# Turning the probabilities of the prompt units by transpose, after scaling them in place

## The chip, the cores and the metric

The kernel runs on one core of a Trainium2 chip. The metric is the device time of one launch in microseconds (us). It was measured in three runs; the median is what a change is compared with. Work is spread over TensorE (PE in the profile, its weight loads PEld), VectorE (DVE), ScalarE (ACT), GpSimd (POOL, which here issues DMAs) and SyncE (SP, which issues the others).

## The reference

The program is one inference step of a two-layer decoder. A prompt of 512 tokens and a sample group of 8 sequences of 8 tokens (each with 2048 cached positions in 16 pages) share the weights. Layer 0 runs two attention mixers side by side, A (top-k selected keys, softmax) and B (stick-breaking weights); layer 1 runs C, a differential attention. Each layer then has a squared-ReLU MLP. Everything is float32. What matters here is how probabilities become outputs.

```python
# mixer A, per query block
s = jnp.einsum('btgrd,btkgd->btgrk', qg, k_sel) * dh ** -0.5
s = jnp.where(valid[:, :, None, None, :], s, -jnp.inf)
p = jax.nn.softmax(s, axis=-1)
o = jnp.einsum('btgrk,btkgd->btgrd', p, v_sel)
...
# mixer C
s = jnp.where(causal, s, -jnp.inf)
p = jax.nn.softmax(s, axis=-1)
p = p[:, 0] - lam * p[:, 1]
o = jnp.einsum('bgrts,bsge->btgre', p, v.astype(f32))
```

## The kernel before, in words

Activations lie transposed (features on partitions, 576 tokens along the free axis). The dense parts stream weight blocks from HBM through a ring and are TensorE work almost alone; they are not touched. Between them stand two attention stages, written out by hand in steps: each engine has one in-order list of instructions, and semaphores tie the lists together.

A *prompt unit* is one block of 128 queries of one pair of heads (layer 0) or one head with its two halves (layer 1) against w = 128, 256, 384 or 512 keys; `i` = 0 to 3 is the block and w = (i + 1) * 128. Layer 0 has 32 units: t = 0 to 15 belong to A, 16 to 31 to B. Layer 1 has 32 units n. Two buffers alternate (`u`). In step t the engines work on several units at once:

- PE: `q_scores(t)` puts the scores into PSUM (L905); `q_turn(t - 2, r)` turns the probabilities of the unit two steps back, block by block of 128x128 (L929 for A, L932 for B), one round for both heads if i is 0 or 1, otherwise a round for each head; `q_sums(t - 2)` multiplies by the values (L943).
- DVE: `q_out(t - 3)`, then `q_mix(t - 1)` (L2209 reciprocal of the sum, L2212 the factors), then `q_max(t)` (L2200 mask and copy out of PSUM into `sp_ab`, L2203 maximum). L2200 of unit t has to wait until unit t - 2 has been turned, as both use one buffer. In steps 1 to 3 it also runs `chosen` (L2175 to L2185), the masks of selected keys.
- ACT: `q_turn_out` (L1590, L1593) copies the turned blocks out of PSUM, `q_exp` (L1555) is the exponential with its row sum.

Layer 1 is alike: `p_turn` (L1177), `p_scores` (L1167), `p_sums` (L1187) on PE, `p_max` (L2469, L2471) then `p_mix(n - 1)` (L2477 to L2483) on DVE, `p_exp` (L1708) and `p_turn_out` (L1717) on ACT.

Between these, the same steps carry the sample group: `keys_a` and `keys_b` (L969, L974, L984; in layer 1 `c_keys`, L1208) against cached keys, transposes of the sample's probabilities (L998; L1218), and `values` (L1024, L1027; L1234). The cached pages arrive through a ring of 4 slots (layer 0, four pages of 320 KB a slot) or 5 slots (layer 1, four pages of 256 KB), loaded in turn by the SP and the POOL queue. A slot is loaded again when PE has finished with it.

The product that turns a block in the kernel before is an ordinary float32 product of the block with a diagonal matrix of row factors (`dg_a`, `dg_c`), so that it scales and turns at once. TensorE records two instructions for each such product.

Of the kernel before, what the change touches and what calls it, by code (L numbers as in the profile page):

```python
# [16 lines left out]
ALU = mybir.AluOpType  # L17
# [4 lines left out]
P = 128  # L22
# [5 lines left out]
T = SEQ + NS  # L28
# [10 lines left out]
KPAD = KEYS + P  # L39
# [96 lines left out]
def trunk(nc, x_t, weights, w_v_ab, gains, subln, lambdas, const, pages, kidx, kv_ab, kv_c,  # L136
          y_t, ak_t, ik_t, bk_t, v_ab, ck_t, v_c):
    with ExitStack() as ctx:
        def sb(name, width, dt=F32):
            return ctx.enter_context(nc.sbuf_tensor(name, [P, width], dt))  # L140
# [6 lines left out]
        C = {n: cst[:, COFF[n]:COFF[n] + w] for n, w in CONST}  # L147
        gain = sb("gain", 64)
        small = sb("small", 64)
# [13 lines left out]
        def area(start, width):  # L163
            return arena[:, start:start + width]
# [5 lines left out]
        RNG0 = 23528  # L170
# [21 lines left out]
        N_I = IQ + 4  # L192
# [8 lines left out]
        tr0 = per0 + IW + PW  # L201
# [5 lines left out]
        trc = vc0 + 5 * 512  # L207
# [16 lines left out]
        ps = [ps_all[:, i * 1024:(i + 1) * 1024] for i in range(4)]  # L224
# [54 lines left out]
        st_p = small[:, 32:48].rearrange("p (r x) -> p r x", r=2)  # L279
        sp_ab = wr0[:, 0:2048].rearrange("p (r x) -> p r x", r=2)  # L280
# [4 lines left out]
        logs_done = sem("logs_done")  # L285

        sp_c = area(trc + 9216, 2048).rearrange("p (r x) -> p r x", r=2)
        dg_c = area(trc + 9216 + 2048, 256).rearrange("p (r x) -> p r x", r=2)
        tp_c = area(trc + 9216 + 2304, 1024).rearrange("p (r x) -> p r x", r=2)
        st_c = small[:, 32:48].rearrange("p (r x) -> p r x", r=2)  # L290
        mx_c = small[:, 48:64].rearrange("p (r x) -> p r x", r=2)
# [3 lines left out]
        def unit_ab(t):  # L295

            body, (r, i) = t % 16 // 8, UNITS_OF["C"][t % 8]
            c = 2 * body + r
            if t < UNITS_A:
                return AQ + c, AK, 0, c, i, t % 2, (i + 1) * P  # L300
            return BQ + c, BK + c, P + c * P, 4 + c, i, t % 2, (i + 1) * P

        def heads_turned(t):

            return [(0, 1)] if unit_ab(t)[4] <= 1 else [(0,), (1,)]

        def rounds_to(t):

            return sum(len(heads_turned(x)) for x in range(t))
# [7 lines left out]
        def unit_c(n):  # L317

            r, i = UNITS_OF["C"][n % 8]
            return n // 8, 2 * (n // 8) + r, i, n % 2, (i + 1) * P  # L320
# [13 lines left out]
        pt_a = norm0[:, 0:KPAD]  # L334
        pt_b = area(0, KPAD)
        om = area(KPAD, 384)
        dg_a = [area(KPAD + 384, 256), area(tr0 + 3 * KPAD + 640, 256)]
        assert KPAD + 640 <= N_I * T
        qz0 = area(tr0 + 3 * KPAD, 640)
        assert tr0 + 3 * KPAD + 896 <= RNG0  # L340
        qz_a = qz0[:, 0:128].rearrange("p (e x) -> p e x", e=2)
        qz_b = qz0[:, 128:384].rearrange("p (e x) -> p e x", e=2)
        sel_e = qz0[:, 384:640].rearrange("p (h e x) -> p h e x", h=2, e=2)
# [224 lines left out]
        def _(pe):  # L568
# [293 lines left out]
            for n, (t, lo, at, w) in enumerate(parts):  # L862
                for s in range(2):
                    for p in range(NB // 2):
                        mm = pe.matmul(t[32 * p:32 * p + 32, lo:lo + w], wz[:, 2 * p + s], relu8[2 * p + s][:, at:at + w],
                                       start=(s == 0), stop=(s == 1))
# [47 lines left out]
            def q_turn(t, r):  # L914

                qc_, kc_, vc_, oc_, i, u, w = unit_ab(t)
                if r >= len(heads_turned(t)):
                    return
                if r == 0:
                    pe.wait_ge(ph["soft"], t + 1)  # L920
                if t:
                    pe.wait_ge(ph["turn_out"], rounds_to(t) + r)
                elif r:
                    pe.wait_ge(ph["turn_out"], r)
                for n, s in enumerate(heads_turned(t)[r]):
                    for j in range(i + 1):
                        out = ps[1][:, n * w + j * P:n * w + (j + 1) * P]
                        if t < UNITS_A:
                            mm = pe.matmul(out, sp_ab[:, u, s * 512 + j * P:s * 512 + (j + 1) * P], dg_a[u][:, s * P:(s + 1) * P],  # L929
                                           start=True, stop=True)  # L930
                        else:
                            mm = pe.transpose(out, qk[:, AQ + 2 * u + s, j * P:(j + 1) * P], C["ident"])  # L932
                mm.then_inc(ph["turned"], 1)
# [107 lines left out]
            for t in range(STEPS_AB):  # L1041
                p, q = t // 8, t % 8
                if t < UNITS_AB:
                    q_scores(t)
                if 2 <= t < UNITS_AB + 2:
                    q_turn(t - 2, 0)
                if q == 1 and p >= 2:
                    pick(p - 2)
                if q < 5 and p:
                    turn_a(p - 1, q)  # L1050
                if q < 5 and p < 4:
                    keys_a(p, q)
                if 2 <= t < UNITS_AB + 2:
                    q_turn(t - 2, 1)
                if q < 5 and p:
                    turn_b(p - 1, q)
                if q < 5 and p < 4:
                    keys_b(p, q)
                if p:
                    for g in ({4: (0,), 5: (1,), 6: (2,), 7: (3, 4)} if p < 4 else {2: (0,), 3: (1,), 4: (2,), 5: (3, 4)}).get(q, ()):  # L1060
                        values(p - 1, g)
                if 2 <= t < UNITS_AB + 2:
                    q_sums(t - 2)
# [94 lines left out]
            cph, sm = PH["C"], SM["c"]  # L1158
# [11 lines left out]
            def p_turn(n):  # L1170

                body, chunk, i, u, w = unit_c(n)
                pe.wait_ge(cph["soft"], n + 1)
                if n:
                    pe.wait_ge(cph["turn_out"], n)
                for j in range(i + 1):
                    mm = pe.matmul(ps[1][:, j * P:(j + 1) * P], sp_c[:, u, j * P:(j + 1) * P], dg_c[:, u], start=True, stop=True)  # L1177
                mm.then_inc(cph["turned"], 1)

            def p_sums(n):  # L1180
# [72 lines left out]
            for n in range(STEPS_C):  # L1253
                b, quarter = n // 4, n % 4
                if 2 <= n < UNITS_C + 2:
                    p_turn(n - 2)
# [525 lines left out]
        def _(dve):  # L1782
# [422 lines left out]
            def q_mix(t):  # L2205

                *_, i, u, w = unit_ab(t)
                dve.wait_ge(ph["exp"], t + 1)
                dve.reciprocal(st_p[:, u, 4:6], st_p[:, u, 2:4])  # L2209
                dve.drain()  # L2210
                for s in range(2):
                    op = dve.tensor_scalar(dg_a[u][:, s * P:(s + 1) * P], C["ident"], st_p[:, u, 4 + s:5 + s], None, ALU.mult)  # L2212
                op.then_inc(ph["soft"], 1)

            def q_copy(t):
# [104 lines left out]
            for t in range(STEPS_AB):  # L2320
                p, q = t // 8, t % 8
                if 3 <= t < UNITS_AB + 3:
                    q_out(t - 3)
                if 1 <= t <= UNITS_A:
                    q_mix(t - 1)
# [136 lines left out]
            cph, sm = PH["C"], SM["c"]  # L2462
# [10 lines left out]
            def p_mix(n):  # L2473

                body, chunk, i, u, w = unit_c(n)
                dve.wait_ge(cph["exp"], n + 1)
                dve.reciprocal(st_c[:, u, 4:6], st_c[:, u, 2:4])  # L2477
                dve.drain()
                dve.scalar_tensor_tensor(st_c[:, u, 6:7], st_c[:, u, 5:6], small[:, 3:4], st_c[:, u, 2:3], ALU.mult, ALU.mult)
                dve.tensor_scalar(dg_c[:, u], C["ident"], st_c[:, u, 4:5], None, ALU.mult)  # L2480
                dve.drain()
                z0, z1 = (sp_c[:, u, s * 512:s * 512 + w] for s in range(2))
                dve.scalar_tensor_tensor(z0, z1, st_c[:, u, 6:7], z0, ALU.mult, ALU.add).then_inc(cph["soft"], 1)  # L2483

            def p_out(n):
                body, chunk, i, u, w = unit_c(n)
# [55 lines left out]
            for n in range(STEPS_C):  # L2542
# [9 lines left out]
                if 1 <= n < UNITS_C + 1:  # L2552
                    p_mix(n - 1)
# [24 lines left out]
            z = hs[:, :, SEQ:T]  # L2578
# [80 lines left out]
```

## Time and profile before

| what | value |
|---|---|
| median of 3 runs | 1925.36 us (1925.31, 1925.36, 1935.9) |
| span of the profiled execution | 1924.2 us |
| PE busy in the span | 1783.5 us (93%) |
| DVE, ACT, POOL busy | 1050.2, 445.3, 270.5 us |
| attention of layer 0 | about 262 to 552 us of the span |
| attention of layer 1 | about 1200 to 1399 us |
| MB moved by DMA | 265.01 |

The profiled execution's time is given as its span, from the first to the last instruction; the median of the runs lies 1.2 us above it. The chain of waits goes back from the last instruction to whatever released each step, and shows what the end hung on. The granted clock of TensorE is 1.0 at 2.4 GHz and 0.5 at 1.2 GHz. A DMA share near 1 means that all 16 DMA engines of the core were at work.

### The profile page before, as it was taken

Reading aid. Unit: us, or ns where it says so; the run is one execution under the profiler, and the core shown is the slowest. Engines: PE = TensorE matmul, PEld = TensorE weight load, DVE = VectorE, ACT = ScalarE, POOL = GpSimd, SP = SyncE. Lnnn points to the kernel's source line nnn. Section 1 sums busy time; section 2 is a strip of 40 time slices with the busy share of each in tenths; the row PEclk is TensorE's granted clock in tenths of the full one; section 3 lists DMA queues with packets and bytes.
Section 4 is the critical chain, followed back from the end, with each engine's and each line's share of the span. In section 5 each row is a group of like instructions: output and inputs, shape, how many; then the busy total and the mean of one; then the engine's idle time right before and its main releaser. Section 6 shows DMA issues by size and latency. Waiting matters only on the chain.

```text
span 1924.2 us, 31256 instructions
## 1 busy us (share of the span) xinstructions
PE 1783.5 (93%) x10762; PEld 1300.3 (68%) x10762; DVE 1050.2 (55%) x2102; ACT 445.3 (23%) x847; POOL 270.5 (14%) x486
## 2 busy tenths in 40 slices
PE   7899977898789999999999999898899999999997
PEld 5466734554566777777777677455576777777775
DVE  2579986768702655653222766677614655552324
ACT  2311125556602211010000300444514110100001
POOL 3001411222210000000000010344200000000000
PEclk9999998999999999999999999899999999999998
DMA  5331163978752112222222233899611121212222
GB/s 180 116 130 65 49 221 130 368 279 304 295 176 66 66 66 88 70 84 80 74 87 71 84 111 131 302 386 385 248 53 57 66 88 66 88 66 88 71 83 71
DMA packets 97168, 265.01 MB, mean 138 GB/s; under 512 B 13761, under 2 KB 22210, under 8 KB 96514
## 3 DMA queue, kind: packets, MB, share of 16 engines
q0 software_dynamic: 47136, 169.90, 25.2%
q1 hardware_dynamic: 45602, 86.73, 12.9%
q10 hardware_dynamic: 4288, 6.51, 1.0%
q8 instruction: 86, 1.41, 0.3%
q14 instruction: 56, 0.46, 0.1%
HBM read 255.27 MB, written 7.82 MB: 137 GB/s over the span
## 4 chain that ended last, share of the span: by engine, by line
PE 69%; DVE 15%; ACT 3%; issue 3%; DMA 3%; DVEq 3%; ACTq 2%; SPq 0%; POOLq 0%; POOL 0%
PE ps L673 43%; PE ps L603 5%; DVE arena L2104 5%; PE ps L1093 4%; PE ps L618 3%; DMA arena<-in_kv_c 2%; PE ps L984 1%; PE ps L1208 1%; DMA arena<-in_kv_ab 1%; ACTq L429 1%; DVE xs L1818 1%; PE ps L929 1%; DVE arena L1816 1%; PE ps L1167 1%; ACTq L428 1%
## 5 line engine op out<-in xcount | busy, mean ns | idle before, releaser
L673 PE MATMUL ps<-arena,wring 128*128 128x288 f32 x1248 | 318.0, 406 | 0.0
L673 PE MATMUL ps<-arena 128*128 128x288 f32 x1216 | 310.6, 406 | 0.0
L673 PEld LDWEIGHTS ps<-arena,wring 128*128 128x128 f32 x1248 | 237.1, 190 | 65.5
L673 PEld LDWEIGHTS ps<-arena 128*128 128x128 f32 x1216 | 231.0, 190 | 63.8
L519 POOL DMA_DIRECT2D wring<-in_weights x174 | 92.7, 533 | 1156.0 <-PE ps L673 741.2
L603 PE MATMUL ps<-hs,wring 128*128 128x288 f32 x960 | 236.9, 408 | 5.8 <-DVE hs L1786 2.6
L603 PEld LDWEIGHTS ps<-hs,wring 128*128 128x128 f32 x960 | 182.8, 191 | 58.4 <-issue 7.9
L673 PE MATMUL ps<-hs,wring 128*128 128x288 f32 x736 | 188.6, 406 | 0.0
L673 PEld LDWEIGHTS ps<-hs,wring 128*128 128x128 f32 x736 | 139.8, 190 | 38.6
L443 POOL DMA_DIRECT2D arena<-in_kv_ab x128 | 68.9, 538 | 292.8 <-PE ps L984 160.3
L1850 DVE TENSOR_TENSOR arena<-wring 128x512 f32<-128x512 f32 x60 | 41.2, 687 | 111.1 <-PE ps L673 110.8
L618 PE MATMUL ps<-hs,wring 128*128 128x288 f32 x320 | 85.1, 422 | 11.2 <-ACT hs L1337 11.2
L2104 DVE TENSOR_SCALAR_CACHE_REDUCE arena<-arena,isel 128x1088 f32<-128x1088 f32 (+1 forms) x124 | 91.3, 793 | 4.6 <-issue 2.1
L1401 ACT ACTIVATE arena<-ps 128x288 f32<-128x288 f32 x30 | 12.3, 411 | 338.7 <-PE ps L673 338.7
L474 POOL DMA_DIRECT2D arena<-in_kv_c x128 | 68.9, 538 | 121.0 <-PE ps L1208 57.7
L618 PEld LDWEIGHTS ps<-hs,wring 128*128 128x128 f32 x320 | 62.2, 197 | 32.9 <-ACT hs L1337 14.4
L1860 DVE TENSOR_TENSOR arena<-wring,arena 128x512 f32<-128x512 f32 x60 | 41.2, 687 | 74.8 <-PE ps L673 74.5
L1416 ACT ACTIVATE arena<-ps 128x288 f32<-128x288 f32 x8 | 3.3, 411 | 301.8 <-PE ps L673 301.8
L1893 DVE TENSOR_TENSOR arena<-arena,ps 128x288 f32<-128x288 f32 x30 | 13.6, 454 | 97.4 <-PE ps L673 97.4
L673 PE MATMUL ps<-hs,arena 128*128 128x288 f32 x240 | 63.1, 406 | 0.0
L1881 DVE SCALAR_TENSOR_TENSOR arena<-arena,norm 128x1152 f32<-128x1152 f32 x32 | 43.1, 1358 | 31.7 <-ACT arena L1401 24.7
L673 PEld LDWEIGHTS ps<-hs,arena 128*128 128x128 f32 x240 | 45.6, 190 | 12.6
(348 smaller groups left out, 2535.2 us busy)
## 6 DMA issues: line engine op xcount, KB each, us to landing
wring<-in_weights POOLq DMA_DIRECT2D x178, 512.0 KB, 4.1
arena<-in_kv_ab SPq DMA_DIRECT2D x128, 320.0 KB, 5.3
arena<-in_kv_ab POOLq DMA_DIRECT2D x128, 320.0 KB, 6.5
arena<-in_kv_c SPq DMA_DIRECT2D x128, 256.0 KB, 7.9
arena<-in_kv_c POOLq DMA_DIRECT2D x128, 256.0 KB, 6.2
arena<-in_w_v_ab SPq DMA_DIRECT2D x1, 2560.0 KB, 10.3
xs<-in_x_t SPq DMA_DIRECT2D x4, 576.0 KB, 6.8
out_y_t<-xs SPq DMA_DIRECT2D x8, 288.0 KB, 2.3
```

The costliest lines, as they stand in the source:

```text
L428: page = eng.value_load(ptab[0:1, t:t + 1], min_val=0, max_val=n_phys - 1)
L443: eng.dma_start(kv_ring[:, slot, pp * width:(pp + 1) * width], source[v, ds(page, 1)].rearrange("o p x -> (o p) x")).then_inc(kv_landed[sl ...
L474: eng.dma_start(kvc_ring[:, n % KVC, pp * 512:(pp + 1) * 512], kv_c[v, ds(page, 1)].rearrange("o p x -> (o p) x")).then_inc(kvc_landed[n % ...
L519: pool.dma_start(wring[:, slot], src.rearrange("p (k m) -> p k m", k=KD)).then_inc(w_landed[slot], 16)
L603: mm = pe.matmul(out[:, h * 512:h * 512 + TH], wring[:, slot, k], inp[:, b * KD + k, h * TH:(h + 1) * TH], start=(b == 0 and k == 0), stop ...
L618: mm = pe.matmul(ps[o % 2][:, h * 512:h * 512 + TH], wring[:, slot, k], thalf(inp[:, b * KD + k], h), start=(b == 0 and k == 0), stop=(b = ...
L673: mm = pe.matmul(banks[:, which], w[:, k], y[:, k], start=(start and k == 0), stop=(stop and k == 3))
L1093: mm = pe.matmul(banks[:, which], w[:, k], y[:, k], start=(k == 0), stop=(k == 3))
L1850: dve.tensor_tensor(s_1, second[:, 0:4], second[:, 4:8], ALU.add).then_inc(w_sums, 1)
L1860: dve.tensor_tensor(s_4, wring[:, g % RING, 4:8], s_2, ALU.subtract).then_inc(w_sums, 1)
L1881: dve.scalar_tensor_tensor(u, u, 0.0, rstd[:, 0:T].unsqueeze(1).broadcast_to([P, 2, T]), ALU.max, ALU.mult).then_inc(scaled, 1)
L2104: dve.tensor_scalar(junk[j], flip[j], held.bitcast(F32)[:, j:j + 1], None, ALU.is_ge, ALU.add, accum_out=cnt[:, j:j + 1])
```

## The change

In layer 0 the row factors are no longer written into a diagonal matrix. VectorE multiplies the probabilities in place by the factor of their row, and TensorE turns them by a transpose against the identity. In layer 1 the second half's probabilities are multiplied in place by its factor and by minus lambda, the first half's by its factor and added, and the result is transposed. The diagonal buffers are gone. Waits, rounds and the order of the lists stay as they were.

```diff
@@ PE, q_turn
                         if t < UNITS_A:
-                            mm = pe.matmul(out, sp_ab[:, u, s * 512 + j * P:s * 512 + (j + 1) * P], dg_a[u][:, s * P:(s + 1) * P],
-                                           start=True, stop=True)
+                            mm = pe.transpose(out, sp_ab[:, u, s * 512 + j * P:s * 512 + (j + 1) * P], C["ident"])
@@ PE, p_turn
-                    mm = pe.matmul(ps[1][:, j * P:(j + 1) * P], sp_c[:, u, j * P:(j + 1) * P], dg_c[:, u], start=True, stop=True)
+                    mm = pe.transpose(ps[1][:, j * P:(j + 1) * P], sp_c[:, u, j * P:(j + 1) * P], C["ident"])
@@ DVE, q_mix
                 for s in range(2):
-                    op = dve.tensor_scalar(dg_a[u][:, s * P:(s + 1) * P], C["ident"], st_p[:, u, 4 + s:5 + s], None, ALU.mult)
+                    z = sp_ab[:, u, s * 512:s * 512 + w]
+                    op = dve.tensor_scalar(z, z, st_p[:, u, 4 + s:5 + s], None, ALU.mult)
                 op.then_inc(ph["soft"], 1)
@@ DVE, p_mix
-                dve.scalar_tensor_tensor(st_c[:, u, 6:7], st_c[:, u, 5:6], small[:, 3:4], st_c[:, u, 2:3], ALU.mult, ALU.mult)
-                dve.tensor_scalar(dg_c[:, u], C["ident"], st_c[:, u, 4:5], None, ALU.mult)
-                dve.drain()
                 z0, z1 = (sp_c[:, u, s * 512:s * 512 + w] for s in range(2))
-                dve.scalar_tensor_tensor(z0, z1, st_c[:, u, 6:7], z0, ALU.mult, ALU.add).then_inc(cph["soft"], 1)
+                dve.tensor_scalar(z1, z1, st_c[:, u, 5:6], small[:, 3:4], ALU.mult, ALU.mult)
+                dve.drain()
+                dve.scalar_tensor_tensor(z0, z0, st_c[:, u, 4:5], z1, ALU.mult, ALU.add).then_inc(cph["soft"], 1)
```

On PE, in steps 7 and 8 of layer 0, before (L905 are scores, L929 the turns, L943 the value products, L998 the sample's transposes, L969 and L974 the sample's products with keys):

```order
L929 MATMUL ps<-arena,wring 128x128 x4
L943 MATMUL ps<-wring,arena 64x128 x4
L905 MATMUL ps<-arena 128x128 x2
L929 MATMUL ps<-arena,wring 128x128 x3
L998 MATMUL ps<-cst,arena 128x128 x4
L969 MATMUL ps<-arena 128x512
L974 MATMUL ps<-arena 32x512 x4
L929 MATMUL ps<-arena,wring 128x128 x3
```

and the same place of the changed kernel (its numbers of lines are two or three lower):

```order
L927 MATMUL ps<-cst,wring 128x128 x4
L940 MATMUL ps<-wring,arena 64x128 x4
L903 MATMUL ps<-arena 128x128 x2
L927 MATMUL ps<-cst,wring 128x128 x3
L995 MATMUL ps<-cst,arena 128x128 x4
L966 MATMUL ps<-arena 128x512
L971 MATMUL ps<-arena 32x512 x4
L927 MATMUL ps<-cst,wring 128x128 x3
```

Nothing moves: the same number of turns stands in the same places, with the identity (`cst`) as second operand.

On DVE, in step 2 of layer 1, before (L2469 and L2471 are `p_max`, L2507 a maximum of the sample):

```order
L2469 TENSOR_TENSOR ps<-ps,cst 128x2x128
L2471 TENSOR_REDUCE small<-ps 128x2
L2477 RECIPROCAL small<-small 128x2
L2479 SCALAR_TENSOR_TENSOR small<-small 128x1
L2480 TENSOR_SCALAR arena<-cst,small 128x128
L2483 SCALAR_TENSOR_TENSOR arena<-arena,small 128x256
L2507 TENSOR_REDUCE small<-arena 128x1 x2
```

and now:

```order
L2467 TENSOR_TENSOR ps<-ps,cst 128x2x128
L2469 TENSOR_REDUCE small<-ps 128x2
L2475 RECIPROCAL small<-small 128x2
L2478 TENSOR_SCALAR arena<-arena,small 128x256
L2480 SCALAR_TENSOR_TENSOR arena<-arena,small 128x256
L2504 TENSOR_REDUCE small<-arena 128x1 x2
```

One instruction of each unit is gone and the remaining first one grows from 128 to w columns; nothing changes place.

## Rows read from the trace of the kernel before

**Rows 1.** The page: the chain that ended last, by engine

```profile
PE 69%; DVE 15%; ACT 3%; issue 3%; DMA 3%; DVEq 3%; ACTq 2%; SPq 0%; POOLq 0%; POOL 0%
```

**Rows 2.** Windows: length, PE, PEld, DVE, ACT, POOL busy, PEclk, DMA share, GB/s

```profile
262.00:395.00 133.00, 111.10 (x1140) 64.26 (x1140) 93.25 (x204) 62.56 (x132) 28.04 (x52) 0.92 0.72 260
393.00:545.00 152.00, 122.99 (x1804) 78.11 (x1804) 108.28 (x171) 88.90 (x131) 38.69 (x72) 0.93 0.82 294
1205.00:1385.00 180.00, 157.42 (x1917) 101.42 (x1905) 132.31 (x358) 88.78 (x221) 62.39 (x116) 0.96 0.96 348
```

**Rows 3.** Groups by line and form: count, busy us, mean ns, idle before

```profile
L929 PE MATMUL ps<-arena,wring 128*128 128x128 f32 x160 | 26.9, 313 | 4.0 <-ACT wring L1593 4.0
L1177 PE MATMUL ps<-arena 128*128 128x128 f32 x160 | 25.7, 294 | 6.8 <-DVE arena L2483 6.8
...
L932 PE MATMUL ps<-cst,arena 128*128 128x128 f32 x80 | 13.8, 288 | 12.9 <-ACT arena L1579 6.6 <-ACT wring L1593 6.3
```

**Rows 4.** Timeline of PE: start, us, instructions, idle before with its releaser

```profile
312.82 2.07 PE L929 MATMUL ps<-arena,wring 128*128 128x128 f32 x8
...
318.80 1.06 PE L998 MATMUL ps<-cst,arena 128*128 128x128 f32 x4
...
330.24 1.16 PE L929 MATMUL ps<-arena,wring 128*128 128x128 f32 x8
331.23 0.60 PE L998 MATMUL ps<-cst,arena 128*128 128x128 f32 x4
```

**Rows 5.** The chain of waits by line: from 262, 292, 322, 380 and 1205 us

```profile
by line: DVE wring L2200 11.0%; DVE small L2203 11.0%; DVEq L2180 8.7%; issue 7.0%; DVE small L2265 6.9%; DVE arena L2181 6.2%; DVEq L2264 6.0%; DVE arena L2183 5.6%; DVE arena L2176 5.3%; DVEq L2177 5.2%; DVE arena L2212 4.8%; ACT wring L1
by line: PE ps L929 41.1%; PE ps L943 14.0%; issue 11.0%; PE ps L905 10.5%; ACT wring L1593 9.9%; DVE wring L2200 6.3%; DVE small L2203 6.2%; PE ps L984 5.3%; DVEq L2202 0.4%; ACT arena L1623 0.4%; DVEq L2198 0.2%; ACTq L1587 0.2%
by line: PE ps L929 22.9%; PE ps L984 19.9%; PE ps L905 9.2%; PE ps L943 9.2%; PE ps L998 8.9%; PE ps L974 7.7%; PE ps L1027 7.4%; PE ps L969 6.6%; ACT wring L1593 4.1%; PE ps L1024 2.6%; PE ps L1012 1.9%; issue 0.4%
by line: PE ps L929 22.1%; PE ps L974 15.8%; PE ps L984 14.3%; DVE wring L2221 8.8%; PE ps L998 8.2%; PE ps L969 6.6%; PE ps L943 6.2%; ACTq L1569 5.7%; PE ps L911 4.9%; PE ps L905 4.9%; PE ps L1038 3.4%; issue 3.3%; PE ps L1036 1.3%; DVEq 
by line: PE ps L1167 23.0%; PE ps L1177 20.6%; DVE small L2471 18.0%; PE ps L1208 8.2%; DVE arena L2483 7.0%; ACT arena L1708 6.4%; DVE ps L2469 5.4%; issue 4.0%; ACT arena L1727 3.1%; DVEq L2481 2.9%; DVE small L2479 2.7%; DVEq L2478 0.9%;
```

The five stretches are 262 to 292, 292 to 303, 322 to 361, 380 to 393 and 1205 to 1221 us.

**Rows 6.** The chain of waits, pieces: start us, us, what

```profile
273.66 0.48 DVE arena L2212 x2
...
314.64 0.31 DVE arena L2212 x2
...
368.43 11.16 DMA arena<-in_kv_ab
...
1376.94 0.89 PE ps L1177 x8
```

**Rows 7.** Windows of TensorE's clock and of the DMAs, columns as in rows 2

```profile
310.00:320.00 10.00, 8.50 (x35) 6.14 (x36) 9.67 (x12) 3.56 (x10) 0.00 (x0) 0.50 0.00 0
...
330.00:360.00 30.00, 29.26 (x342) 17.14 (x340) 17.99 (x40) 16.58 (x35) 8.61 (x16) 1.00 0.96 346
...
361.00:380.00 19.00, 16.41 (x332) 12.27 (x328) 16.52 (x33) 10.08 (x19) 6.46 (x12) 1.00 1.03 390
...
1220.00:1230.00 10.00, 9.58 (x65) 4.25 (x63) 5.94 (x18) 4.71 (x16) 2.68 (x5) 0.77 0.51 171
...
1228.00:1370.00 142.00, 126.57 (x1653) 82.27 (x1649) 109.82 (x299) 69.53 (x181) 55.36 (x103) 1.00 1.04 381
```

**Rows 8.** Groups of DVE by line and form, columns as in rows 3

```profile
L2212 DVE TENSOR_SCALAR arena<-cst,small 128x128 f32<-128x128 f32 x32 | 7.8, 287 | 1.2
...
L2135 DVE TENSOR_SCALAR arena<-arena 128x512 f32<-128x512 f32 x1 | 0.5, 481 | 0.0
...
L2480 DVE TENSOR_SCALAR arena<-cst,small 128x128 f32<-128x128 f32 x32 | 9.1, 283 | 0.0
L2479 DVE SCALAR_TENSOR_TENSOR small<-small 128x1 f32<-128x1 f32 x32 | 7.0, 219 | 2.7 <-issue 0.4
...
L2483 DVE SCALAR_TENSOR_TENSOR arena<-arena,small 128x512 f32<-128x512 f32 x8 | 6.0, 751 | 1.7 <-issue 1.3
```

More of the change, by code:

```diff
@@ L287, in trunk @@
         sp_c = area(trc + 9216, 2048).rearrange("p (r x) -> p r x", r=2)
-        dg_c = area(trc + 9216 + 2048, 256).rearrange("p (r x) -> p r x", r=2)
         tp_c = area(trc + 9216 + 2304, 1024).rearrange("p (r x) -> p r x", r=2)
@@ L336, in trunk @@
         om = area(KPAD, 384)
-        dg_a = [area(KPAD + 384, 256), area(tr0 + 3 * KPAD + 640, 256)]
-        assert KPAD + 640 <= N_I * T
+        assert KPAD + 384 <= N_I * T
         qz0 = area(tr0 + 3 * KPAD, 640)
-        assert tr0 + 3 * KPAD + 896 <= RNG0
+        assert tr0 + 3 * KPAD + 640 <= RNG0
         qz_a = qz0[:, 0:128].rearrange("p (e x) -> p e x", e=2)
@@ L2478, in p_mix @@
                 dve.drain()
-                dve.scalar_tensor_tensor(st_c[:, u, 6:7], st_c[:, u, 5:6], small[:, 3:4], st_c[:, u, 2:3], ALU.mult, ALU.mult)
-                dve.tensor_scalar(dg_c[:, u], C["ident"], st_c[:, u, 4:5], None, ALU.mult)
+                z0, z1 = (sp_c[:, u, s * 512:s * 512 + w] for s in range(2))
+                dve.tensor_scalar(z1, z1, st_c[:, u, 5:6], small[:, 3:4], ALU.mult, ALU.mult)
                 dve.drain()
-                z0, z1 = (sp_c[:, u, s * 512:s * 512 + w] for s in range(2))
-                dve.scalar_tensor_tensor(z0, z1, st_c[:, u, 6:7], z0, ALU.mult, ALU.add).then_inc(cph["soft"], 1)
+                dve.scalar_tensor_tensor(z0, z0, st_c[:, u, 4:5], z1, ALU.mult, ALU.add).then_inc(cph["soft"], 1)
             def p_out(n):
```

## Prediction

> **What bounds the kernel now.** I read the chain of waits first. It lies on PE for 69% of the span and on DVE for 15% [rows 1]; most of PE's part is the dense layers, which the change doesn't touch. What it touches lies in three stretches of the windows: the products of mixer A in layer 0 (262 to 395 us), the rest of that stage (393 to 545 us, no edit), and layer 1's attention (1205 to 1385 us). PE is busy for 111 of 133 us in the first and 157 of 180 us in the third, while the DMA share is 0.72 and 0.96 [rows 2]. So I look at which of PE, DVE and DMA the chain follows, piece by piece.
>
> From 262 to 292 us the chain is DVE alone: its masks, maxima and factors follow one another [rows 5]. From 292 to 303 us it is mostly PE, 41.1% of it the turns. From 303 to 322 us it is DVE again, which works on the sample's scan; the turns are not what is late, but the factors are in the chain there [rows 6]. From 322 to 361 us it is PE almost alone, 22.9% turns [rows 5]. From 361 to 380 us it is the page transfers: one of 11.16 us in the chain [rows 6], with the DMA share at 1.03 and 390 GB/s [rows 7]. From 380 to 393 us PE and DVE, 22.1% turns. In layer 1 the chain follows turns, scores and DVE up to about 1221 us, 20.6% of it turns [rows 5]; from 1228 to 1370 us the DMA share is 1.04 at 381 GB/s throughout [rows 7]. That stretch can hardly be shortened by any engine. After 1370 us engines set the pace again.
>
> **The change, part by part. PE.** L929 and L1177 have 160 records each, two for each product, so 80 blocks a layer; L932, which turns B's units by transpose, has 80 records [rows 3] for the same 80 blocks of 16 units. So a transpose is one record. A turn of four blocks takes 1.16 us as products (x8) and 0.60 us as transposes (L998 x4) at the full clock: 0.56 us or 48% less. At half clock it is 2.07 against 1.06 us, 49% less [rows 4]. The records' starts give about 0.14 us a block, so 160 x 0.14 = 22.4 us of PE time go in all. On the path only these count:
>
> - 292 to 303 us: 41.1% of 11 = 4.5 us of turns in the chain [rows 5], of which 48% go: 2.2 us.
> - 322 to 361 us: 22.9% of 39 = 8.9 us, so 4.3 us. But this stretch ends in the transfers of 361 to 380 us, which run at their ceiling. They come earlier only as far as the DMAs idled before. From 330 to 360 us the share is 0.96 against 1.03 [rows 7]: 30 x 0.07 = 2.1 us of idle time, and about 0.5 us from turns ahead of the first slot freed. I take 2.6 us; bounds 0.5 and 4.3.
> - 380 to 393 us: 22.1% of 13 = 2.9 us, 1.4 us less.
> - 1205 to 1221 us: 20.6% of 16 = 3.3 us, 1.6 us less. These steps lead to the first slots freed for sequence 1: in 1220 to 1230 us the DMA share is still 0.51 [rows 7]. If they come 1.6 us earlier, the saturated stretch starts and ends 1.6 us earlier.
> - 1228 to 1370 us: nothing. The DMAs are the cover that takes what PE saves here, 26 of the 32 units; if the cover were gone, 26 x 2.5 x 0.14 = 9 us would come out.
> - The tail: the last unit's turn of 0.89 us in the chain [rows 6], 0.4 us less.
>
> That makes 2.2 + 2.6 + 1.4 + 1.6 + 0.4 = 8.2 us.
>
> **DVE in layer 0.** A factor operation took 287 ns on 128 columns; the same operation on 512 columns took 481 ns (L2135, in place of which the new one stands as the nearest row: data and result in `arena`, a factor for each row) [rows 8]. That is (481 - 287) / 384 = 0.51 ns a column. A unit has two of them, so it costs 0, 0.13, 0.26 and 0.39 us more at w = 128, 256, 384 and 512: 4 x 0.78 = 3.1 us over 16 units. The trace has no such operation that writes over its own source in `wring`. From below, it could cost no more than before, 0; a gain is excluded, as it has at least as many columns. From above, it could cost as much as L2483 on 512 columns, which reads two tensors, 751 ns [rows 8]: (751 - 287) / 384 = 1.2 ns a column. In the chain stand units 0, 1 and 2 (to 292 us) and 5 and 6 (303 to 322 us) [rows 5, 6]: 0 + 0.13 + 0.26 + 0.13 + 0.26 = 0.8 us more; bounds 0 and 1.9. I take 0.8, since L2135 is the same operation. What is queued behind is the mask and maximum of the next unit (L2200, L2203), for which ACT and PE's next scores wait. The others have idle time before L2200 as cover.
>
> **DVE in layer 1.** The coefficient (219 ns) goes, and the factor (283 ns on 128 columns) becomes an operation of w columns with two factors, which the trace doesn't show; by the rows above 0.29 to 0.48 us [rows 8]. The first two overlapped, so the latency before the last operation hardly moves: 0.13 us less at w = 128, 0.07 more at 512. PE does wait for it, 6.8 us in all [rows 3], but I count it at nothing, between 0.1 us a unit less and 0.2 us more (751 ns at 512 columns where the term has 480, and less below), which in the five or six units outside the DMAs' stretch is from -0.5 to +1.2 us.
>
> Sum: 0.8 - 8.2 = 7.4 us less. The span of 1924.2 us becomes 1916.8; with the 1.2 us between span and median that is **1918.0 us**.
>
> **What the clock may do.** In 310 to 320 us the granted clock was 0.50 after PE had waited for DVE, and over the first stretch it was 0.92, over the rest of layer 0, where the turns are already transposes, 0.93 [rows 2, 7]. By these rows turning by transpose does not cost clock, and I keep the sum. The Trainium skill ("TensorE: Matmul & The Clock Gate", Part 4: PE-mode transpose) says that a transpose isn't counted as PE activity in the way that a product is; by that rule the granted clock would fall more often and part of the gain be lost; what that would do is worked out from rows under the third rival.
>
> **The rivals.** *The DMAs take nearly all of it.* The ring's slots are freed earlier, but the transfers end when they did. For it: 1.03 and 1.04 in two stretches. Against it: the DMA share is 0.51 and 0.72 where the units start, and from 393 to 545 us it is 0.82 [rows 2, 7]. Then only 2.2 us (292 to 303 us) and 0.4 us of the tail less 0.8 us are left: 1.8 us, 1923.6 us.
>
> *Every saving counts.* If the saturated stretches are only DMAs that are issued as early as PE allows, and would go faster, all 22.4 us less 0.8 come out: 1903.8 us. Against it: 381 GB/s flat over 142 us looks like a ceiling and not like a pace.
>
> *The clock falls (slower than before).* The place is the steps with little other PE work, in which the turns are a large part of what PE does: 292 to 322 us and 1205 to 1225 us, where the clock is low already, and their like later. A stretch of 10 us at half clock, like that of 310 to 320 us [rows 7], costs up to 5 us where PE is the path. Four more of them are 20 us: 1918.0 + 20 = 1938 us. From one and a half on (7.4 / 5) the kernel is slower than before.
>
> *The change doesn't do what it says.* If a transpose of data that DVE has just written were split in two records as the product is, PE would save nothing: 1925.4 + 0.8 = 1926.2 us. L932's 80 records [rows 3] speak against it.
>
> **How the numbers follow.** The forecast, a partial gain with 1912 to 1922.5 us, gets 0.60; the DMAs take it 0.20; every saving, or most of it (below 1910 us), 0.08; the clock 0.06, of which two thirds over 1%; nothing saved 0.03; something unseen, on either side, 0.03. The bounds of the terms (0.5 to 4.3 for 2.6; 0 to 1.9 for 0.8; -0.5 to +1.2) move the forecast by some 3 us each way, and if half of the covered 14 us (22.4 - 8.2) is not covered, 7 more come out: 1908. Above, the first and fourth case reach 1926.5. So the range is 1908 to 1926.5 us. About 1% (19 us) is what a measurement of this kernel can tell from no change: faster by more than that 0.05, within it 0.90, slower 0.05.
>
> **What would show it.** In the changed kernel's profile: L927 and L1174 with 80 records each and a busy time near 13 us in place of 26; a turn of four blocks at 0.60 us. L2210 near 0.28 to 0.48 us by width. The 322 to 361 us stretch shorter by about 3 us and transfers next to it at 390 GB/s as before; more waits of PE for `in_kv_ab` and `in_kv_c`. The saturated stretch of layer 1 as long as before, 142 us or more, but some 7 us earlier. Wrong would be: that stretch shorter by several us (then it was no ceiling), the granted clock over 262 to 395 us well below 0.92, or L2210 at twice the time given.

## The result and the profile after

The changed kernel takes 1925.53 us (median of 18 runs, 1918.97 to 1932.51), the kernel before 1930.21 us in runs between them on the same chip (18 runs, 1925.13 to 1935.9). The ratio is 0.9977, 95% interval 0.9966 to 0.9988: 4.4 us less, between 2.3 and 6.5, where 7.4 were forecast. The forecast of 1918.0 us starts from the three runs of before shown then (1925.36). The change works, with 0.6 of the expected effect.

The single profiled executions point the other way: span 1926.7 us after (the execution's own time 1928.48) against 1924.2 before. Each is one of 18 that lie within some 14 us, so I read them by stretches and take the total from the runs. The clock goes with this: within each kernel's own runs the longer ones have the lower mean granted clock. Over all its runs the changed kernel's mean is 0.9668, that of before 0.9701 to 0.9709 in the three sets of runs that list it.

The groups by line and form that answer to [rows 3, 8], of the changed kernel (L927 and L1174 are the turns of the prompt, L929 those of B's units, formerly L932; L2210 replaces L2212, L2478 replaces L2479 and L2480):

```profile
L927 PE MATMUL ps<-cst,wring 128*128 128x128 f32 x80 | 15.9, 320 | 6.8 <-ACT wring L1590 5.1 <-issue 1.7
L1174 PE MATMUL ps<-cst,arena 128*128 128x128 f32 x80 | 15.6, 297 | 6.9 <-DVE arena L2480 6.8
...
L929 PE MATMUL ps<-cst,arena 128*128 128x128 f32 x80 | 14.6, 301 | 8.2 <-ACT wring L1590 6.3 <-ACT arena L1576 1.8
...
L2210 DVE TENSOR_SCALAR wring<-wring,small 128x512 f32<-128x512 f32 x8 | 3.6, 492 | 0.3
...
L2210 DVE TENSOR_SCALAR wring<-wring,small 128x256 f32<-128x256 f32 x8 | 2.5, 354 | 0.3
...
L2210 DVE TENSOR_SCALAR wring<-wring,small 128x128 f32<-128x128 f32 x8 | 2.0, 289 | 0.3
...
L2478 DVE TENSOR_SCALAR arena<-arena,small 128x512 f32<-128x512 f32 x8 | 4.4, 546 | 0.6
...
L2478 DVE TENSOR_SCALAR arena<-arena,small 128x128 f32<-128x128 f32 x8 | 2.8, 347 | 0.6
```

A transpose is one record, 80 in place of 160 in each layer. Their busy time is 15.9 and 15.6 us, not 13. The 48% of the prediction were read from turns of four blocks, and shorter turns save less, as one block in layer 1 shows (0.39 us before, 0.27 now, the same unit):

```profile
1231.62 0.39 PE L1177 MATMUL ps<-arena 128*128 128x128 f32 x2
...
1232.20 0.27 PE L1174 MATMUL ps<-cst,arena 128*128 128x128 f32 x1
```

In layer 0 the clock adds to it: 19 of the 80 records of L927 ran at half clock, wholly or in part, against 26 of L929's 160. L2210 grows by 0.53 ns a column, from 289 to 492 ns, as the term had it (0.51, from 287 to 481). L2478 costs 54 to 58 ns more than the one-factor form on 512 and 128 columns (58 and 64 ns on 256 and 384).

The timeline of PE, changed kernel: start, us, instructions, idle before with its releaser.

```profile
329.08 0.66 PE L927 MATMUL ps<-cst,wring 128*128 128x128 f32 x4
329.57 0.60 PE L995 MATMUL ps<-cst,arena 128*128 128x128 f32 x4
...
384.97 0.60 PE L927 MATMUL ps<-cst,wring 128*128 128x128 f32 x4
...
391.08 0.66 PE L995 MATMUL ps<-cst,arena 128*128 128x128 f32 x4 [2.00 <-ACT norm L1597]
391.66 3.62 PE L981 MATMUL ps<-arena 128*32 128x512 f32 x16
```

A turn of four blocks takes 0.60 us in place of 1.16 [rows 4]. Ahead of 391 us PE waits 2.00 us for ACT, and then it runs the sample's products at half clock. The same two rows stand in the kernel before, at 394 us:

```profile
394.63 0.66 PE L998 MATMUL ps<-cst,arena 128*128 128x128 f32 x4 [2.00 <-ACT norm L1600]
395.22 3.59 PE L984 MATMUL ps<-arena 128*32 128x512 f32 x16
```

The windows of the changed kernel that answer to [rows 2, 7] (length, busy us of PE, PEld, DVE, ACT and POOL, PEclk, DMA share, GB/s):

```profile
262.00:395.00 133.00, 107.14 (x1077) 53.01 (x1076) 99.03 (x210) 63.99 (x134) 28.57 (x52) 0.87 0.71 260
393.00:545.00 152.00, 123.40 (x1765) 79.03 (x1760) 105.44 (x162) 86.34 (x126) 38.59 (x72) 0.91 0.81 290
...
1205.00:1385.00 180.00, 149.52 (x1791) 90.03 (x1784) 133.57 (x329) 88.18 (x224) 64.45 (x120) 0.95 0.97 357
...
330.00:360.00 30.00, 28.92 (x404) 16.27 (x402) 22.31 (x54) 19.96 (x43) 9.68 (x18) 1.00 1.02 382
...
357.00:376.00 19.00, 13.68 (x326) 10.42 (x320) 17.50 (x33) 9.94 (x20) 6.58 (x12) 1.00 1.03 393
...
1228.00:1370.00 142.00, 120.90 (x1566) 74.54 (x1564) 108.85 (x268) 69.60 (x181) 54.23 (x101) 0.98 1.02 376
```

Three things are to be seen. The DMA share from 330 to 360 us is 1.02 where it was 0.96, and 19 us next to it move 393 GB/s (390 before): the transfers took up the time that PE gave. In layer 1 the transfers run at 376 GB/s over 142 us while PE is busy 6 us less: they went no faster. And the granted clock from 262 to 395 us is 0.87 where it was 0.92: one of the three signs that the prediction gave for being wrong.

PE's waits for the caches' transfers (idle us, times, longest), kernel before:

```profile
PE ps L1024 <- DMA arena<-in_kv_ab: 11.3, 9, 2.8
...
PE ps L1208 <- DMA arena<-in_kv_c: 5.0, 6, 1.5
PE ps L1234 <- DMA arena<-in_kv_c: 4.5, 8, 1.2
...
PE ps L974 <- DMA arena<-in_kv_ab: 3.3, 3, 2.9
```

and changed kernel:

```profile
PE ps L1205 <- DMA arena<-in_kv_c: 11.9, 9, 3.7
...
PE ps L1021 <- DMA arena<-in_kv_ab: 8.9, 6, 2.6
...
PE ps L1231 <- DMA arena<-in_kv_c: 7.4, 10, 1.7
...
PE ps L971 <- DMA arena<-in_kv_ab: 2.4, 2, 2.0
```

In layer 1 (`in_kv_c`) what PE saves turns into waits for pages, 9.5 us before and 19.3 now. In layer 0 (`in_kv_ab`) it doesn't.

The stage's stretches, from the starts of the steps' first scores, show where the time went. Steps 0 to 8 hold the prediction's stretches up to 316 us, steps 8 to 16 end in the page transfers, 16 to 18 are 380 to 393 us, and 18 to the end has no edit; it ends with the first product of the dense part (L603). In layer 1, steps 0 to 5 lead to the saturated stretch, 5 to 31 are in it, and the tail follows. The starts of six of these steps, kernel before:

```profile
363.05 0.92 PE L905 MATMUL ps<-arena 64*128 64x384 f32 x4
...
1197.78 0.49 PE L1167 MATMUL ps<-arena 64*128 64x128 f32 x4
...
1226.41 0.70 PE L1167 MATMUL ps<-arena 64*128 64x256 f32 x4
...
1367.34 1.13 PE L1167 MATMUL ps<-arena 64*128 64x512 f32 x4
```

and changed kernel:

```profile
359.37 0.92 PE L903 MATMUL ps<-arena 64*128 64x384 f32 x4
...
1202.21 0.49 PE L1164 MATMUL ps<-arena 64*128 64x128 f32 x4
...
1226.99 0.70 PE L1164 MATMUL ps<-arena 64*128 64x256 f32 x4
...
1369.41 1.13 PE L1164 MATMUL ps<-arena 64*128 64x512 f32 x4
```

So layer 1's steps 0 to 5 took 28.6 us and now 24.8, steps 5 to 31 took 140.9 and now 142.4. Step 14 of layer 0 comes 3.7 us earlier (359.37 against 363.05). The same reading of all profiles, in us; "pair" is the same kernel profiled again, and the columns to the right are the experiments of the next section:

| stretch | before | after | pair | layer 0 only | layer 1 only | PE only | DVE only | doubled |
|---|---|---|---|---|---|---|---|---|
| L0, 0 to 8 | 61.3 | 60.6 | 60.4 | 60.6 | 63.4 | 59.6 | 61.5 | 61.1 |
| L0, 8 to 14 | 46.4 | 43.6 | 44.4 | 43.4 | 46.4 | 43.5 | 46.7 | 46.2 |
| L0, 14 to 16 | 13.3 | 14.0 | 13.8 | 14.2 | 15.4 | 16.7 | 13.5 | 13.4 |
| L0, 16 to 18 | 23.4 | 22.9 | 22.6 | 22.8 | 23.1 | 19.8 | 23.0 | 23.0 |
| L0, 18 to end, no edit | 152.6 | 159.3 | 153.8 | 154.6 | 153.7 | 154.0 | 155.9 | 153.2 |
| L1, 0 to 5 | 28.6 | 24.8 | 24.9 | 27.0 | 25.8 | 24.9 | 27.5 | 25.9 |
| L1, 5 to 31 | 140.9 | 142.4 | 141.8 | 140.9 | 140.6 | 140.1 | 140.7 | 140.3 |
| L1, 31 to end | 31.9 | 31.5 | 31.6 | 31.2 | 32.4 | 32.1 | 31.8 | 32.2 |

The edited stretches of layer 0 (0 to 18) fell from 144.4 us to 141.0, 141.2 and 141.1 in three profiles: 3.3 us, where the terms make 2.2 + 2.6 + 1.4 - 0.8 = 5.4. But the profile of layer 1 only, whose layer 0 is that of before, took 148.3 us for the same steps; against it they fell by 7.2. With one profile a kernel, the size of this gain is not known to better than some 4 us. Layer 1 as a whole fell from 201.4 to 198.7 and 198.3, or by some 2 us against the kernels with products there (199.1 to 201.4), where the terms make 2.0. That the changed kernel's first profile is longer than before's lies in code that nobody touched: 159.3 against 152.6 us.

Those steps aren't neutral, though. Near their end the chain of waits holds one page transfer in each of the eight profiles. In the kernel before and in the changed one it is:

```profile
540.73 7.07 DMA arena<-in_kv_ab
...
537.05 10.74 DMA arena<-in_kv_ab
```

The transfer takes 7.1 to 9.4 us in the four profiles where PE's work in layer 0 is as long as before, and 9.5 to 10.7 in the four where it is shorter. From the first step of layer 0's stage to the dense part the first four take 296.8 to 302.0 us (mean 299.1), the others 293.7 to 300.3 (mean 296.2): 2.9 us less, where PE's terms make 2.2 + 2.6 + 1.4 = 6.2 (some 6.0 with DVE's share in these eight). The prediction let the saving pass through 393 to 545 us without a term.

### The profile page after: what moved, and what is told of

Same layout as the page of the kernel before. It is cut to its first block, busy times and chain, and to the rows that moved or that the text cites. A ratio compares the mean times of both kernels' runs of the same rounds, so it can differ in the third digit from the quotient of the medians.

```text
span 1926.7 us, 30904 instructions
## 1 busy us (share of the span) xinstructions
PE 1773.7 (92%) x10602; PEld 1284.6 (67%) x10602; DVE 1054.6 (55%) x2070; ACT 445.5 (23%) x847; POOL 270.3 (14%) x486
## 4 chain that ended last, share of the span: by engine, by line
PE 70%; DVE 13%; DMA 6%; issue 4%; ACT 3%; DVEq 2%; ACTq 1%; SPq 1%; POOLq 0%; POOL 0%
PE ps L671 43%; PE ps L601 6%; DVE arena L2101 5%; PE ps L1090 5%; DMA arena<-in_kv_c 4%; PE ps L616 3%; DMA arena<-in_kv_ab 2%; PE ps L981 1%; PE ps L1024 1%; DVE xs L1815 1%; DVE arena L1813 1%; PE ps L940 1%; PE ps L903 1%; PE ps L995 1%; PE ps L1205 1%
```

## The experiments

The first four ask which half of the change brings what. Each was timed over 12 runs, against 35 runs of the kernel before on the same chip (median 1928.09 us, mean clock 0.9709).

**Layer 0 only, layer 1 only.** In one, `q_turn` and `q_mix` are the changed ones and `p_turn` and `p_mix` those of before; in the other the reverse.

```
# layer 0 only                          # layer 1 only
q_turn: pe.transpose(...)               q_turn: pe.matmul(..., diagonal)
q_mix:  scales in place                 q_mix:  writes the diagonals
p_turn: pe.matmul(..., diagonal)        p_turn: pe.transpose(...)
p_mix:  writes the diagonals            p_mix:  scales in place
```

> Only layer 0's units scale in place and turn by transpose; layer 1 is that of the kernel before. Theory S (sum: each place gives what its term said): 5.4 us less than before (2.2 + 2.6 + 1.4 - 0.8). Theory C (clock: PE's time is saved as forecast, but with less matrix work the granted clock falls more often, and a part is given back in layer 0): 1 to 3 us less, mean granted clock lower than before's by 0.003 or more. Theory D (the page transfers take it): 0 to 2 us less, granted clock unchanged. The changed kernel as a whole measured 4.4 us less.

> Only layer 1's units scale in place and turn by transpose; layer 0 is that of the kernel before. Theory S: 2.0 us less (1.6 + 0.4). Theory C: 0 to 2 us less, with more time at half clock between 1200 and 1400 us. Theory D: as theory S, since the terms of layer 1 count the saturated stretch at nothing already. If layer 1 gives more than 3 us, the factors on DVE, counted at nothing, are a gain.

Measured: layer 0 only 1927.07 us, ratio 0.9994 (0.9979 to 1.0010), some 1.1 us less (between 4.0 less and 1.9 more); layer 1 only 1928.66 us, ratio 0.9990 (0.9974 to 1.0005), some 1.9 us less (5.0 less to 1.0 more). Neither alone can be told from nothing; together they are 3.0 us, in line with 4.4. Layer 1's value is that of its terms (2.0). Layer 0's lies below its 5.4, the whole interval with it. The mean clock of layer 0 only is 0.9668, that of layer 1 only 0.9695.

**PE only, DVE only.** The first transposes, while DVE still writes the diagonals, which nobody reads then: the scaling is left out of its results. The second scales in place and turns by a product with the identity.

```
# PE only
-mm = pe.matmul(out, sp_ab[...], diagonal, start=True, stop=True)
+mm = pe.transpose(out, sp_ab[...], C["ident"])
# DVE only, both layers
-mm = pe.transpose(out, sp_ab[...], C["ident"])
+mm = pe.matmul(out, sp_ab[...], C["ident"], start=True, stop=True)
```

> TensorE turns by transpose in both layers, but VectorE does what it did before (it still writes the diagonals, which nothing reads now): the scaling of layer 0 by the row sums is left out, and of layer 1's first half too. It gives PE's part of the change alone. Theory S: 8.2 us less than before. Theory C: 4 to 6 us less, with a mean granted clock 0.003 to 0.007 below before's. If VectorE's factors cost more than the 0.8 us forecast, this kernel lies by so much below the changed kernel.

> VectorE scales in place in both layers as in the change, but TensorE turns by a product with the identity (two records a block, as before). It gives VectorE's part of the change alone. Theory S: 0.8 us more than before (bounds 0 to 1.9 in layer 0, -0.5 to +1.2 in layer 1), clock unchanged. Rival theory V (VectorE's part is where the missing 3 us are): 3 us more or over.

Measured: PE only 1924.11 us, ratio 0.9979 (0.9967 to 0.9992), 4.0 us less, between 1.5 and 6.4; DVE only 1930.33 us, ratio 1.0008 (0.9995 to 1.0021), 1.5 us more, with the forecast's 0.8 well inside. The DVE terms were sound within that (between 1.0 less and 4.0 more). What came short is PE's 8.2. The windows of both over 262 to 395 us, PE only first:

```profile
262.00:395.00 133.00, 106.00 (x1098) 55.82 (x1091) 94.86 (x209) 64.88 (x136) 29.56 (x55) 0.89 0.71 263
```

```profile
262.00:395.00 133.00, 111.15 (x1144) 64.86 (x1140) 95.92 (x207) 63.14 (x134) 28.32 (x52) 0.91 0.70 258
```

The mean clock of PE only over its runs is 0.9682, of DVE only 0.9706 (before 0.9709). The lower clock goes with the transposes, not with DVE's work.

**Each transpose twice.** Two accounts of that lower clock are possible. A transpose may not count for the clock as a product does (C1), or PE just works less around its waits, since a transpose takes half the time (C2). The line of the transpose is written twice, so that PE works as long as with products, and only by transposing.

```
 mm = pe.transpose(out, sp_ab[...], C["ident"])
+mm = pe.transpose(out, sp_ab[...], C["ident"])
```

> The changed kernel with every transpose of a prompt unit issued twice into the same place, so that a block costs TensorE two records (about 0.22 us) as the product did. The result is that of the reference. Theory C1 (a transpose holds the clock less than a product does, whatever the time it takes): the mean granted clock stays at the changed kernel's 0.967 or below, and the time lies above the kernel before by the clock's part, 3 us or more. Theory C2 (only the time in which TensorE works counts): granted clock back at 0.971 as in the kernel before, time about 1 us above the kernel before, as when VectorE's part alone is changed. Theory D (the transfers, not the clock): time within 1 us of the changed kernel.

Measured: 1929.02 us, ratio 0.9998 (0.9979 to 1.0016), mean clock 0.9705. The kernel before in that call: median 1929.94 us over 35 runs, clock 0.9702. The changed kernel timed again in it: 0.9657. The doubled kernel's window and its turns (two lines now, L927 and L928):

```profile
262.00:395.00 133.00, 110.60 (x1148) 62.37 (x1144) 97.11 (x208) 63.66 (x134) 28.41 (x52) 0.91 0.70 258
```

```profile
L927 PE MATMUL ps<-cst,wring 128*128 128x128 f32 x80 | 22.4, 312 | 4.3 <-ACT wring L1592 4.3
...
L928 PE MATMUL ps<-cst,wring 128*128 128x128 f32 x80 | 21.2, 296 | 0.0
```

160 transposing records do for the clock what 160 records of products did. So C1 falls, and C2 stands: it is working time that is missing. One turn after another shows it. The chain of waits has three turns between 293 and 302 us; in the kernel before and in the changed one they are:

```profile
293.51 1.65 PE ps L929 x6
...
298.44 1.70 PE ps L929 x8
...
300.81 1.17 PE ps L929 x8
```

```profile
294.04 0.90 PE ps L927 x3
...
298.23 1.06 PE ps L927 x4
...
299.96 1.13 PE ps L927 x4
```

The third turn is at the full clock in all four profiles with two records a block, the doubled one among them, and at half clock in all four with one (granted clock 1.00 and 0.50). Half the records at half the clock take as long as before, 1.13 us against 1.17. The Trainium skill ("TensorE: Matmul & The Clock Gate", Part 4: PE-mode transpose) says that transposes don't count as PE activity in the same way; here the measurement differs and decides. That the time is also that of before says less, since the doubled transposes take up the path as well; it lies 1.8 us (means) above the changed kernel timed beside it, which doesn't tell the clock from the transfers.

**The changed kernel again**, to see how far a comparison repeats.

> The changed kernel once more, unchanged, beside the others on one chip. Expected again: 2.3 to 6.5 us below the kernel before, mean granted clock 0.004 lower. If the two kernels' clocks agree this time, theory C falls.

Measured: 1926.06 us, ratio 0.9987 (0.9970 to 1.0004), 2.5 us less. That agrees with the first interval in its overlap (0.9970 to 0.9988) and warns that 4.4 is no sharper than its interval. The window again has the low clock:

```profile
262.00:395.00 133.00, 108.30 (x1077) 54.21 (x1076) 99.16 (x210) 63.88 (x134) 28.48 (x52) 0.86 0.71 261
```

**Filling PE's waits, 89 products.** If missing work is what costs the clock, then products without use, put where PE waits, should raise it, and should let the change come out at its whole worth. 56 stand in layer 0's stage and 33 in layer 1's, in both kernels at the same places. A few stand behind an added wait for a copy by ACT, which the kernels without fillers don't have there.

```
+def fill(k, bank=7):
+    for _ in range(k):
+        pe.matmul(ps_all[:, 512 * bank + 384:512 * bank + 512],
+                  C["ident"], C["ident"], start=True, stop=True)
...
+fill({32: 7}.get(t, 0))
 q_turn(t - 2, 0)
```

> The changed kernel with 89 products of the identity with itself (results not used) put where TensorE waited in the trace: 56 in layer 0's stage, 33 in layer 1's, among them both ends of the stages. Theory C (the clock takes back the difference): mean granted clock up by 0.005 or more, time 4 us or more below the changed kernel, and 6 to 9 us below before_fill, which has the same 89 products: the change is worth its forecast sum when the clock is held. Theory D (transfers): 4 us or less below before_fill, as without the fillers. Fillers that are in the way would cost up to 22 us if none of their time were idle.

> The kernel before with the same 89 products at the same places as after_fill. Both theories: granted clock up, time somewhat below the kernel before (2 to 6 us) if the places were idle. It is the base for after_fill: theory C expects after_fill 6 to 9 us below it, theory D 4 us or less.

Measured: with fillers the changed kernel takes 1917.39 us, ratio 0.9929 (0.9909 to 0.9950), clock 0.9795; the kernel before 1920.76 us, ratio 0.9958 (0.9942 to 0.9974), clock 0.9825. In means the changed kernel won 10.1 us (1926.9 to 1916.8), the other 8.7 us (1929.9 to 1921.2). So the mean clock has a price here: about 0.7 us for each 0.001. Among the runs of one kernel, 0.001 goes with 0.7 to 1.5 us (1.0 over all kernels), which is less of a proof, since a wait from elsewhere lengthens a run and lowers its clock at once. But the two stand 4.4 us apart (means; 3.4 by medians), where 6 to 9 were expected. That expectation missed. The clocks were not equal either, 0.003 apart, which at that price is 2.1 us.

**153 products.** The same, with 64 more (and a few more added waits) in the weakest places of before's and after's profiles, 22 of them in the dense parts, to bring both to one clock. C is the theory that the change is worth its 7.4 us at equal clocks; W that it is worth 4.4 whatever the clock.

```
+fill(13)                    # ahead of keys_a at t == 0
+fill({16: 4, 17: 5, 24: 3, 25: 2}.get(t, 0))   # ahead of turn_b
...
```

> The changed kernel with 153 products of the identity with itself (the 89 of after_fill and 64 more: 13 before the first keys of layer 0, 14 before the sample's turns of steps 16, 17, 24 and 25, 15 before value products that wait for pages, 11 in each of the two dense openings that wait for the norm). Theory C: granted clock above 0.9795, 1916.8 us or less. The difference to before_fill2 is what the change is worth with the clock nearly held: 6 to 8 us if the clocks of the two lie within 0.001 of each other; if they still differ by 0.003, some 4 to 5 us. Theory W (the change is worth only 4.4 us whatever the clock): 3.5 to 5 us at equal clocks too.

> The kernel before with the same 153 products. Theory C: granted clock above 0.9825, at or below the 1921 us of before_fill. Fillers that lie on the path would show as a higher time at a higher clock.

Measured: changed kernel 1913.17 us (7 runs), ratio 0.9917 (0.9887 to 0.9947), clock 0.9857; kernel before 1923.55 us (12 runs), ratio 0.9964 (0.9944 to 0.9984), clock 0.9858. At equal clocks the means are 9.0 us apart, give or take 3.4. The kernel before missed its expectation: its clock rose above 0.9825, but its time did not stay at or below 1921 us. Its 7.2 us against no fillers, for 0.0157 of clock, are a price of 0.46 us for each 0.001; the changed kernel's 13.4 us for 0.0200, against its own runs without fillers in the call before, are 0.67. Windows of the changed kernel with 153 products:

```profile
262.00:395.00 133.00, 108.98 (x1152) 61.84 (x1150) 99.01 (x210) 63.66 (x134) 28.59 (x52) 0.95 0.72 264
393.00:545.00 152.00, 128.50 (x1968) 87.58 (x1970) 106.86 (x168) 88.03 (x130) 38.59 (x72) 0.99 0.86 305
1205.00:1385.00 180.00, 152.94 (x1919) 95.87 (x1920) 132.80 (x322) 91.02 (x216) 60.76 (x114) 0.98 0.92 338
```

and of the kernel before with the same:

```profile
262.00:395.00 133.00, 115.02 (x1188) 69.70 (x1180) 91.30 (x199) 60.87 (x129) 27.99 (x52) 0.94 0.70 252
393.00:545.00 152.00, 132.61 (x1919) 90.36 (x1918) 108.47 (x171) 89.18 (x132) 38.59 (x72) 0.97 0.84 300
1205.00:1385.00 180.00, 159.45 (x2018) 104.33 (x2010) 134.06 (x362) 91.00 (x223) 62.78 (x117) 1.00 0.96 351
```

Taken alone this favours C, with W just outside. A second look takes some of that back. The fillers aren't free in the kernel with products: its steps 8 to 14 took 46.4 us bare (46.2 to 46.7 in the four profiles with two records a block), 48.7 with 89 and 50.1 with 153 of them. With transposes they took 43.6, 43.7 and 44.0. So 0.1 us (43.7 - 43.6) and 0.4 us of filler lie in the path there, against 2.3 and 3.7. Without the difference of 3.3 us, the pair of 153 is 5.7 us apart; the pair of 89 is 4.4 - 2.2 + 2.1 = 4.3 us apart, with its clocks levelled. These estimates lie between W and C, and the spread of 3.4 us covers both. The pairs don't settle the worth at equal clocks.

## Why the prediction came out too large

The mechanism of the saving was right, but the step that took the clock to be untouched failed, and the sum came out too large: 4.4 us of 7.4. By its steps:

- **The transpose itself: right.** One record, 0.60 us for four blocks, half the PE time.
- **292 to 303 us, 2.2 us, with DVE's 0.8 in the stretch: too large.** The three turns in the chain took 4.5 us (1.65 + 1.70 + 1.17) and now 3.1 (0.90 + 1.06 + 1.13): 1.4 us less, not 2.2, and by the same rows 0.8 and 1.0 less against the profiles of layer 1 only and DVE only. The whole of steps 0 to 8 fell by 0.7 to 0.9 us against before's profile, where the terms make 1.4, but by 2.8 to 3.0 against layer 1 only's.
- **322 to 361 us, 2.6 us: nearly right.** Steps 8 to 14 fell by 2.9, 2.0 and 3.0 us, and the transfer-bound steps 14 to 16 took 0.7, 0.5 and 0.9 back against before's profile: 1.5 to 2.2 net, the DMA share at 1.02 where 0.96 was. Bounding this term by the DMAs' idle time and not by PE's 4.3 us is what kept it near.
- **380 to 393 us, 1.4 us: missed.** Steps 16 to 18 fell by 0.5 to 0.8 us, against layer 1 only's profile by 0.2 to 0.6. The turns got shorter, but PE waits 2.00 us for ACT L1597 in both kernels and then runs 3.6 us of products at half clock in both. The chain's share of turns was read over the whole stretch, and what ends it isn't a turn.
- **1205 to 1221 us, 1.6 us, and the saturated stretch, 0: right in sum.** Steps 0 to 5 took 24.8 to 25.8 us in the four profiles with one record a block there and 25.9 to 28.6 in the four with two, 2.2 less on the mean (the 25.9 is that of the doubled transposes), and steps 5 to 31 no less (140.1 to 142.4 against 140.3 to 140.9). The layer's stage as a whole is 1.5 us shorter on the mean of the same profiles (198.2 against 199.7); within either group they spread by 1.7 and 3.0. What missed is where it begins: 1226.99 against 1226.41 us, not 7 us earlier, as layer 0's unedited part took longer in that profile.
- **More waits for the caches' transfers: right in layer 1 only.** PE's waits for `in_kv_c` went from 9.5 to 19.3 us, those for `in_kv_ab` from 14.6 to 11.3. In layer 0 the transfer near the stage's end, for which the working has no term, is longer in the chain (10.2 us against 8.4 on the mean of four profiles each).
- **The tail, 0.4 us:** 31.5, 31.6, 32.1 and 32.4 us with the transposes, 31.2 to 31.9 with products; nothing is to be seen.
- **DVE, 0.8 us and 0:** 1.5 us measured, between -1.0 and +4.0; right within that. L2478 cost 0.06 us a unit more than assumed. The upper bounds of the terms (2.6 - 0.5, 1.9 - 0.8 and 1.2) add up to 4.4 us, not to "some 3 us each way".
- **"By these rows turning by transpose does not cost clock, and I keep the sum": this step failed.** The rows compared two stretches with different neighbours, 0.92 and 0.93, and couldn't show what happens when work is taken out of one. Over all runs the clock was 0.9668 (18 runs) and 0.9657 (12) with the change, 0.9668 with layer 0's part, 0.9682 with the transposes alone; 0.9701 to 0.9709 without them, 0.9706 with DVE's part and 0.9705 with doubled transposes. In the profiles' records from 262 to 560 us, PE was at half clock (1.2 in place of 2.4 GHz) for 41, 53, 57 and 46 us where it worked as long as before (before, layer 1 only, DVE only, doubled), and for 68, 66, 71 and 59 us where it didn't (after, again, layer 0 only, PE only). At 0.7 us for each 0.001, 0.9709 - 0.9668 costs 2.9 us, and 7.4 - 2.9 = 4.5. That this meets the measured 4.4 is partly luck: the price was 0.5 to 0.7 with fillers, and with 0.9701 for before the difference is 2.3 us at 0.7.

What is shown: the lower clock comes with the shorter PE work, not with the kind of operation, and clock has that price, with fillers at least. What isn't shown is that the whole missing 3.0 us are clock. Against before's profile, layer 0's terms were too large by some 2 us (3.3 against 5.4), against layer 1 only's profile they weren't (7.2); part of a shortfall there is itself the lower clock, as in the third turn, and part may be the page transfers, those near the stage's end too. PE only fits badly: 8.2 less 1.9 for its clock would be 6.3, at the edge of what was measured (1.5 to 6.4). The split between clock, turns and transfers stays open.

Of the rivals, the one by the clock had the right mechanism at a small price: 0.0041 of clock over 1924 us is 2 x 0.0041 x 1924 = 15.8 us more at half clock, which cost about 3 us where the rival's price of 5 us for each 10 would make 8. The DMAs took nearly all in layer 1's long stretch, as the forecast itself had it; 1.8 us in all, as that rival has it for the whole kernel, lies outside the measured 2.3 to 6.5, though inside the interval of the repeat (0.9970 to 1.0004). That every saving counts is excluded by the 142 us at 376 GB/s and by the 4.4 us themselves.

**A version that beats both:** the changed kernel with 153 fillers, 1913.17 us, 0.9917 (0.9887 to 0.9947) of the kernel before in its call.

## What to carry to other kernels

Halving a PE operation in steps where PE waits for others saves path time and takes work away from PE, and here the granted clock fell with it; compare the mean granted clock over many runs, not only the shorter instruction, and price the clock by an experiment. Where a transfer ceiling follows, cap the gain by the DMAs' idle time ahead of it, and where the chain's share of an operation is multiplied out, look first at which wait ends the stretch, at the widths of which the operation's price was read, and at the transfers behind it. In a kernel with such waits, products without use in them can be worth more than the edit: here 7 to 13 us against 4, though past 89 of them the kernel with products gained nothing more.

## What the runs showed of the hardware

Three things were unexpected. Half the records can save nothing: a turn of four blocks as transposes took 1.13 us at a granted clock of 0.50, where as products it took 1.17 at 1.00. 89 products of 128 by 128, whose results nobody reads, made either kernel 9 to 10 us faster, with a mean clock that rose from 0.966 to 0.980 and from 0.970 to 0.983. And a DVE operation with a second factor for each row took 546, 480, 412 and 347 ns on 512, 384, 256 and 128 columns, against 492, 416, 354 and 289 with one factor (in another tile): the second cost 54 to 64 ns, with no growth by width.
